# Two pieces of a late projection moved between the first expert batches, three loaded ahead, attention evictions by ScalarE

**Trace summary.** One profiled execution on the slowest core, in us unless ns is written; L12 is line 12 of the kernel. 1 busy time (PEld: TensorE's weight loads), 2 busy tenths in 40 slices (PEclk: granted clock), 3 DMA queues, 4 the chain that ended last, 5 costly groups with the idle time before them and its releaser, 6 DMA issues.

```text
span 1788.2 us, 15589 instructions
## 1 busy us (share of the span) xinstructions
PE 1355.9 (76%) x4828; PEld 795.7 (44%) x4828; DVE 1319.7 (74%) x3007; ACT 389.0 (22%) x897; POOL 591.9 (33%) x518
## 2 busy tenths in 40 slices
PE   8998857988998776498788675888677776655554
PEld 7865653865664652144376232344464321111111
DVE  2514279778777388968767897889668979888887
ACT  0133121113432121355111222544101220000000
POOL 0000023324333133343343443435324446544440
PEclk9999988989999888698899987899889888777777
DMA  7544349989899977899999999999999999999995
GB/s 275 235 141 163 117 187 423 421 348 394 346 373 406 386 308 294 360 406 378 419 418 419 420 418 420 393 398 402 416 417 421 422 421 422 421 422 422 421 421 235
DMA packets 98979, 649.65 MB, mean 363 GB/s; under 512 B 10448, under 2 KB 11984, under 8 KB 23248
## 3 DMA queue, kind: packets, MB, share of 16 engines
q0 software_dynamic: 73728, 536.90, 73.3%
q1 hardware_dynamic: 25168, 111.76, 15.9%
HBM read 646.52 MB, written 2.10 MB: 363 GB/s over the span
## 4 chain that ended last, share of the span: by engine, by line
PE 39%; DVE 29%; DMA 24%; issue 4%; ACT 3%; POOL 1%; DVEq 0%; SPq 0%; POOLq 0%; ACTq 0%
DMA ring<-in_uv,idx 13%; PE psum L1409 11%; DVE ring L951 11%; PE psum L1219 9%; DMA proj<-in_w_chunks 6%; PE psum L1370 5%; PE psum L1204 4%; DVE y_dve L973 3%; DMA proj<-in_uv,idx 3%; DMA wbuf<-in_w_chunks 2%; PE psum L1275 2%; DVE proj L951 2%; PE psum L1337 2%; PE psum L1349 1%; PE psum L1304 1%
## 5 line engine op out<-in xcount | busy, mean ns | idle before, releaser
L640 POOL DMA_INDIRECT ring<-in_uv,idx x439 | 504.4, 1149 | 1051.8 <-PE psum L1409 676.7
L1409 PE MATMUL psum<-ring,proj 128*128 128x512 f32 x1108 | 595.6, 685 | 245.2 <-DVE proj L968 132.4
L951 DVE CUSTOM_DVE_ANT_0 ring<-ring,h 128x1024 f32<-128x1024 f32 x439 | 521.8, 1222 | 70.1 <-DMA ring<-in_uv,idx 66.3
L1409 PEld LDWEIGHTS psum<-ring,proj 128*128 128x128 f32 x1108 | 227.1, 215 | 575.8 <-issue 239.1
L1136 ACT ACTIVATE gelu<-dots 128x2 f32<-128x2 f32 x256 | 51.4, 203 | 824.2 <-DVE dots L951 823.8
L973 DVE SCALAR_TENSOR_TENSOR y_dve<-ring,wts,y_dve 128x1024 f32<-128x1024 f32 x162 | 207.4, 1280 | 2.0
L1409 PE MATMUL psum<-proj 128*128 128x512 f32 x172 | 102.4, 727 | 58.7 <-DVE proj L968 48.2
L1219 PE MATMUL psum<-wbuf,proj 128*128 128x256 f32 x576 | 131.3, 383 | 0.0
L640 POOL DMA_INDIRECT proj<-in_uv,idx x73 | 87.1, 1193 | 108.4 <-PE psum L1409 88.1
L1219 PEld LDWEIGHTS psum<-wbuf,proj 128*128 128x128 f32 x576 | 108.9, 192 | 20.7 <-issue 5.6
L773 DVE TENSOR_REDUCE negmax<-psum 128x1 f32<-128x512 f32 x64 | 42.7, 688 | 90.3 <-PE psum L1275 89.9
(11 more groups left out here) (175 smaller groups left out, 1398.7 us busy)
## 6 DMA issues: line engine op xcount, KB each, us to landing
wbuf<-in_w_chunks SPq DMA_DIRECT2D x28, 1024.0 KB, 20.1
proj<-in_w_chunks SPq DMA_DIRECT2D x26, 1024.0 KB, 18.6
ring<-in_w_in SPq DMA_DIRECT2D x17, 1024.0 KB, 9.9
wbuf<-in_w_in SPq DMA_DIRECT2D x12, 1024.0 KB, 9.1
ring<-in_w_chunks SPq DMA_DIRECT2D x10, 1024.0 KB, 5.0
ring<-in_uv,idx POOLq DMA_INDIRECT x439, 14.5
work<-in_w_chunks SPq DMA_DIRECT2D x16, 256.0 KB, 16.1
ring<-in_xT SPq DMA_DIRECT2D x4, 512.0 KB, 6.8
```

Of the source, the lines that this page charges most:

```text
L640: nc.gpsimd.indirect_dma_start(out=slot(n), out_offset=None, in_=uv_d, in_offset=bass.IndirectOffsetOnAxis(ap=idx[c % 2][:, i:i + 1], axis ...
L951: ins = v.tensor_tensor_reduce(out=u, in0=u, in1=h[B // BATCHES % 2][:], scale=1.0, scalar=0.0, op0=ALU.mult, op1=ALU.add, accum_out=dots[ ...
L1409: ins = t_.matmul(bank[j][:], diag_of(n), slot(n)[:, D + j * 512:D + (j + 1) * 512], start=False, stop=False, skip_group_check=True)
```

**Old kernel.**

- median of 3 runs: 1787.2 us (1785.9 to 1792.01)
- profiled execution: its own time, span: 1790.02 us, 1788.2 us
- PE / DVE / ACT / POOL busy share: 76% / 74% / 22% / 33%
- DMA, mean over the span: 363 GB/s, 649.65 MB
- gathers (software queue): 536.90 MB, 73.3% of 16 engines' span
- chain that ended last: PE 39%, DVE 29%, DMA 24%, issue 4%, ACT 3%
- DMA GB/s in slices 5 to 20 (of 40): 117 187 423 421 348 394 346 373 406 386 308 294 360 406 378 419

**Computes.**

```python
proj = x @ w_in                                   # 1024 x 4352: q, k, v of A and B, gate logits
ya = gqa_attention(rope(rms(qa)), rope(rms(ka)), va)        # 8 heads of 64
yb = rms(softmax(q1 k1) @ vb - lam * softmax(q2 k2) @ vb)   # 4 heads of 128
merged = sigmoid(gA) * (ya @ w_proj_a) + sigmoid(gB) * (yb @ w_proj_b)
h = layer_norm(alpha * x + merged @ w_out)

# per token: 8 heads, two sets of 128 keys each
s = einsum('thid,hind->thin', h @ w_query, sub_keys)
sv, si = top_k(s, 16)
cv, ci = top_k(sv[.., 0, :, None] + sv[.., 1, None, :], 16)
experts = i1 * 128 + i2                           # si at ci // 16 and ci % 16
a = einsum('td,thkd->thk', h, u_table[experts])
y = einsum('thk,thkd->td', gelu(a) * softmax(cv), v_table[experts])
out = layer_norm(alpha * h + y)
```

**Modification.** Two late pieces (0 and 1) are projected between the first four pairs of batches instead of in the loop (`early_tile`, `early_copy`), so the loop has six pieces and twelve batches. The four batches that it loses go to places 17 and 18 of `ORDER` in block 1: "G3" after query0 and "G2" after query1. The weights of pieces 2, 3 and 4 get homes in unused columns of `proj` and are loaded once the key tiles are copied, beside the first block's attention; pieces 5 and 6 follow 1 and 0 in their buffers. The attention's outputs are evicted from PSUM by ScalarE instead of VectorE, in all blocks, with the reciprocal left on VectorE. The compare tiles `eq` and indices `sif` of the selection are bfloat16 instead of float32.

```diff
--- before.py
+++ after.py
@@ -70,7 +70,7 @@
 W_BUFS = 4
-DVE_STEPS = 210
+DVE_STEPS = 202
 FIN_STEPS = 5
@@ -93,7 +93,7 @@
          "chooseC0", "top3", "G0", "cand1", "best1", "G0", "chooseA1", "exp1", "G0", "chooseB1", "G0", "chooseC1",
          "ln2_rows", "G0"]
-USED = "-xxxxxxxxxxx--x-x--xx-x-x-x-x-x-"
+USED = "-xxxxxxxxxxx--x-xxxxx-x-x-x-x-x-"
 BATCHES = SLOTS // BATCH
@@ -110,11 +110,16 @@
                + ["subln", "y_tiles", "y_copy", "sigmoid", "branches", "merge", "m_tiles", "m_copy", "outproj",
                   "ln1_rows", "ln1", "h_tiles", "h_copy", "query0", "qq_copy0", "keys0", "query1", "s_copy0", "qq_copy1", "keys1",
                   "query2", "s_copy1", "top0", "qq_copy2", "keys2", "query3", "top1", "cand0", "best0", "s_copy2",
-                  "qq_copy3", "keys3", "s_copy3", "begin", "chooseA0", "exp0", "chooseB0", "chooseC0", "top2", "E",
-                  "top3", "cand1", "E", "best1", "E", "chooseA1", "exp1", "chooseB1", "E", "chooseC1"])
+                  "qq_copy3", "keys3", "s_copy3", "begin", "chooseA0", "exp0", "chooseB0", "chooseC0",
+                  "early_tile0", "top2", "E", "early_copy0", "early_tile1", "top3", "cand1", "early_copy1", "E",
+                  "early_tile2", "best1", "early_copy2", "early_tile3", "E", "early_copy3", "early_tile4", "chooseA1",
+                  "exp1", "early_copy4", "chooseB1", "E", "early_tile5", "chooseC1", "early_copy5"])
 EARLY = 2 * FIRST_ORDER.count("E")
-LATE_PIECES = 8
+EARLY_PIECES, LATE_PIECES = 2, 8
+DONE = EARLY + 2 * (LATE_PIECES - EARLY_PIECES)
 LOOP_CH = LATE_PIECES
@@ -199,6 +204,13 @@
         diags = [proj[:, i * COLS + 512:i * COLS + 512 + P] for i in range(NB)]
+        def late_home(p):
+            if 2 <= p <= 4:
+                c = (p - 1) * COLS + QA + D
+                return proj[:, c:c + 2048]
+            return wbuf[:, p % 2, :]
@@ -257,7 +269,8 @@
         cand = [work[:, (2 + n) * 1024:(2 + n) * 1024 + HEADS // 2 * CANDS].rearrange("p (h n) -> p h n", h=HEADS // 2)
                 for n in range(2)]
-        eq = [W(n).rearrange("p (k a) -> p k a", a=TOPK) for n in range(2)]
+        eq = [work[:, n * 1024:n * 1024 + 512].bitcast(BF16).rearrange("p (k a) -> p k a", a=TOPK) for n in range(2)]
         def small(n, i, width=SLOTS // 2):
             return work[:, (2 + n) * 1024 + i * (SLOTS // 2):(2 + n) * 1024 + i * (SLOTS // 2) + width]
@@ -277,7 +290,7 @@
         tiles_by_act = sem("tiles_by_act")
         tiles_by_dve = sem("tiles_by_dve")
         xT_late_landed = sem("xT_late_landed")
-        late_landed = [sem("late_landed0"), sem("late_landed1")]
+        late_landed = [sem(f"late_landed{p}") for p in range(QG_CH)]
         late_tiles_ready = sem("late_tiles_ready")
         late_tiles_copied = sem("late_tiles_copied")
         key_meansq_ready = sem("key_meansq_ready")
@@ -309,6 +322,7 @@
         pT_ready = sem("pT_ready")
         o_ready = sem("o_ready")
         o_taken = sem("o_taken")
+        rsum_inverted = sem("rsum_inverted")
         y_ready = sem("y_ready")
         y_tiles_ready = sem("y_tiles_ready")
         yT_ready = sem("yT_ready")
@@ -450,10 +464,10 @@
             by_pe.extend(n for n in gathers_of(B) if n not in summed_by_dve(B, by_dve))
         first_block(lambda name, b: None, count)
-        for B in range(EARLY, EARLY + 2 * LATE_PIECES):
+        for B in range(EARLY, DONE):
             count(B, LATE_BY_DVE)
         for b in range(1, NB):
-            in_order(lambda name, b: None, lambda B: None, count, b, EARLY + 2 * LATE_PIECES if b == 1 else 0)
+            in_order(lambda name, b: None, lambda B: None, count, b, DONE if b == 1 else 0)
         for B in range((NB - 1) * BATCHES, NB * BATCHES):
             count(B, LAST_BY_DVE)
         number = {n: k for k, n in enumerate(by_pe)}
@@ -464,7 +478,7 @@
             taken = []
             in_order(lambda name, b: joins.update({taken[-1] + 1 + RING + b - 1: b}) if name == "merge" else None,
                      lambda B: taken.extend(gathers_of(B)), lambda B, by_dve: None, b,
-                     EARLY + 2 * LATE_PIECES if b == 1 else 0)
+                     DONE if b == 1 else 0)
         free = collections.deque(range(RING))
         uses = collections.Counter()
         for n in range(NB * SLOTS):
@@ -573,12 +587,18 @@
                 sp.wait_ge(out_ready, c + 1)
                 sp.dma_start(out_d[ds(c * P, P), :], y_out).then_inc(out_stored, 16)
+            def load_late(p):
+                sp.dma_start(late_home(p), win_d[(KV_CH + p) * P:(KV_CH + p + 1) * P, :]).then_inc(late_landed[p], 16)
             sp.sem_inc(out_stored, 16)
             for n in range(OUT_W, QUERY_W + 4):
                 sp.wait_ge(*tile_ready(PIECES[min(NCH - WI_BUFS + n - OUT_W, NCH - 1)], 0))
                 load_first(n)
+            sp.wait_ge(kT_ready, 5)
+            for p in (2, 3, 4):
+                load_late(p)
             sp.wait_ge(y_tiles_ready, 1)
             sp.dma_start(xblk, x_d[ds(0, P), :]).then_inc(x_landed, 16)
             load_rope(1)
@@ -595,14 +615,12 @@
                          xT_d[1:NB].rearrange("b p c -> p b c")).then_inc(xT_late_landed, 16)
             load_sub_keys(0, 2)
             load_sub_keys(0, 3)
-            for j in range(2):
-                sp.wait_ge(query_ready, 5 + j)
-                sp.dma_start(wbuf[:, j, :], win_d[(KV_CH + j) * P:(KV_CH + j + 1) * P, :]).then_inc(late_landed[j], 16)
-            for p in range(2, QG_CH):
-                sp.wait_ge(late_tiles_ready, (p - 1) * LATE)
-                sp.dma_start(wbuf[:, p % 2, :], win_d[(p + KV_CH) * P:(p + KV_CH + 1) * P, :]
-                             ).then_inc(late_landed[p % 2], 16)
+            for p, used in ((0, 5), (1, 6)):
+                sp.wait_ge(query_ready, used)
+                load_late(p)
+            for p, done in [(6, 1), (5, 2)] + [(p, p - 1) for p in range(7, QG_CH)]:
+                sp.wait_ge(late_tiles_ready, done * LATE)
+                load_late(p)
             def round_(b, before):
                 stream(b, before)
@@ -786,14 +804,7 @@
                 u = step - 3
                 if 0 <= u < AH:
                     dve.wait_ge(probs_ready, b * NSM + u + 1)
-                    steps.alone(v.reciprocal(rs_inv[:, u:u + 1], rsum[:, u:u + 1]))
-                    dve.wait_ge(o_ready, b * UNITS + u + 1)
-                    v.tensor_scalar(yab[:, u * HD:(u + 1) * HD], o_bank(b, u)[:, 0:HD],
-                                    rs_inv[:, u:u + 1], None, ALU.mult).then_inc(o_taken, 1)
-                elif AH <= u < UNITS:
-                    dve.wait_ge(o_ready, b * UNITS + u + 1)
-                    c0 = AH * HD + (u - AH) * 2 * HD
-                    v.tensor_copy(yab[:, c0:c0 + 2 * HD], o_bank(b, u)[:, 0:2 * HD]).then_inc(o_taken, 1)
+                    v.reciprocal(rs_inv[:, u:u + 1], rsum[:, u:u + 1]).then_inc(rsum_inverted, 1)
             def stages(name, b):
                 if name == "rope":
@@ -903,7 +914,7 @@
                 pa, pb = small(n, 0).bitcast(U32), small(n, 1).bitcast(U32)
                 paf, pbf, e1, e2 = [small(n, i) for i in (2, 3, 4, 5)]
                 tail, row, wide = [small(n, i) for i in (8, 9, 10)]
-                sif = small(n, 6, SLOTS).rearrange("p (h i k) -> p h i k", h=4, i=2)
+                sif = small(n, 6, SLOTS // 2).bitcast(BF16).rearrange("p (h i k) -> p h i k", h=4, i=2)
                 if part == "A":
                     steps.wait()
@@ -1013,11 +1024,11 @@
                 in_order(stages, dots_of, sums_of, b, done)
                 finish(b - 1, add_up(b - 1))
-            for B in range(EARLY, EARLY + 2 * LATE_PIECES):
-                if B == EARLY + 2 * ROPE_PIECE:
+            for B in range(EARLY, DONE):
+                if B == EARLY + 2 * (ROPE_PIECE - EARLY_PIECES):
                     stages("rope", 1)
                 batch(B, LATE_BY_DVE)
-            round_(1, EARLY + 2 * LATE_PIECES)
+            round_(1, DONE)
             for b in range(2, NB):
                 round_(b, 0)
             for B in range((NB - 1) * BATCHES, NB * BATCHES):
@@ -1070,6 +1081,16 @@
             def attend(b, step):
+                u = step - 3
+                if 0 <= u < AH:
+                    act.wait_ge(rsum_inverted, b * AH + u + 1)
+                    act.wait_ge(o_ready, b * UNITS + u + 1)
+                    a.activation(yab[:, u * HD:(u + 1) * HD], o_bank(b, u)[:, 0:HD], ACT.Copy,
+                                 scale=rs_inv[:, u:u + 1]).then_inc(o_taken, 1)
+                elif AH <= u < UNITS:
+                    act.wait_ge(o_ready, b * UNITS + u + 1)
+                    c0 = AH * HD + (u - AH) * 2 * HD
+                    a.activation(yab[:, c0:c0 + 2 * HD], o_bank(b, u)[:, 0:2 * HD], ACT.Copy).then_inc(o_taken, 1)
                 u = step - 2
                 if 0 <= u < UNITS:
                     act.wait_ge(pT_tiles_ready, b * UNITS + u + 1)
@@ -1080,8 +1101,16 @@
```

(52 more changed lines are left out.)

**After the run.** The kernel now needs 1.1% more time.

The changed kernel takes 1809.75 us (median, 1807.7 to 1812.8) against 1789.61 us for the kernel before: ratio 1.0114, 95% interval 1.0084 to 1.0143. It is 20 us slower, where 14 us less was forecast.

What follows compares the result with a forecast made beforehand. DMA was taken to set the end where full, TensorE to bound the late projection loop. Terms -24.2 + 3.5 + 1 + 5.2 + 3 - 2 - 1 = -14.5 us gave 1773 us, range 1762 to 1785.

Steps and rivals of the forecast that it cites:

- ScalarE's evictions and the bfloat16 compare: In the attentions and the selection: ScalarE evicting outputs and the bfloat16 compare together gain 1 us.
- the strongest way to a slower kernel: ScalarE waits for attention outputs before copies, 2 us per attention in four; query stage 15 us more; 1796 us, slower 0.09.
- Two pieces leave the loop: Late projection loop: two pieces of 12.1 us each, three tiles and one summed slot apiece, go, -24.2 us.
- the last tile and backlog: First batches: six moved tiles mostly fit beside VectorE's selection; the last tile adds 3.5 us, backlog 1 us.
- The query stage takes eight gathers: Query stage: three moved gathers on TensorE add 5.2 us, five on VectorE fit its idle time; imperfect fit adds 3 us.
- The other fear: Query stage: the added gathers delay the query weights, counted within 15 us more there in the slower case.
- The early loads: Three pieces loaded early take 3.1 MB, 7.5 us, out of the full DMA stretch; counted as 2 us gained.

**Why the prediction was wrong.**

The forecast was 1773 us, 14 us faster; the kernel took 1809.75 us against 1789.61.

**The cause of the loss is the place of ScalarE's evictions in its order.** ScalarE takes its instructions in the order of the program. In attention step s the changed ScalarE first waits for attention output s-3 and, for the narrow outputs, for VectorE's reciprocal, then evicts, then copies the transposed probabilities of s-2, then takes the exponentials of s. TensorE forms output s-3 only behind the transposes of s-2, so a copy that could have begun once the transposes were done now waits for a product that it does not need. In the trace ScalarE's waits for transposes (7.9 us around the first attention's last steps) gave way to waits for products (10.6 and 4.9 us) and once for the reciprocal (3.6 us). With VectorE evicting, the product ran beside that copy. With the evictions put behind the copy and the exponentials of the same step, and nothing else altered, the kernel took 1777.71 us instead of 1809.75. With the evictions back on VectorE it took 1779.78 us, and moving them alone to ScalarE in the kernel before, with nothing else changed, cost 30.9 us.

**How 12.4 us arise in one short stretch.** In the first block's last attention steps TensorE has no other work. For the same 72 matmuls and transposes the stretch went from 18.90 to 31.30 us: TensorE's busy time from 12.51 to 19.42 us, +6.9 us, and its idle time from 6.4 to 11.9 us, +5.5 us. The longer busy time goes with the clock: its mean over the stretch was 0.91 of 2.4 GHz before and 0.60 after, near the lower level of 1.2 GHz, while from 97 to 148 us TensorE had been busy for 50.5 and 50.3 of 51 us at full clock. The clock fell by a factor of 1.52, the busy time grew by 1.55; with the evictions last it was 0.93 and 12.51 us again. Four transposes took 1.04 us instead of 0.60. One whole step went from 3.74 to 7.00 us: 1.61 us for the product that now stands in it, 0.20 us for the eviction (0.31 us, less 0.11 us by which the copy behind it is shorter in the chain), 1.39 us for slower scores and transposes, and small gaps between them. The Trainium skill ("TensorE: Matmul & The Clock Gate", Part 1) says that the array runs at 1.2 GHz after idling and at 2.4 GHz when kept busy; by that rule the added waits would also slow the work between them, and the trace agrees.

**In the second and third block's rounds it came back through the DMA.** Beside their attention these steps of TensorE also hold the sums that free gather slots. In 80 us that start 63.4 us into the second block's round the DMA moved 350 GB/s where it had moved 392, in 80 us that start 67.6 us into the third's 358 instead of 397; with the evictions last it moved 397 GB/s in both. The missing 42 and 39 GB/s are 3.4 and 3.1 MB, an estimated 8.0 and 7.4 us at 421 GB/s; those two rounds took 6.5 and 7.9 us longer. That the late copies held up the sums, and these the gathers, is read from the order of the instructions; no run tested it by itself. In block 1, where tiles of the late projection stand between the steps, the same evictions cost nothing: from its first scores to the first query product it took 168.0 us in the kernel before with the evictions moved alone, and 170.3 us without.

**The steps of the prediction, one by one.**

- "ScalarE's evictions and the bfloat16 compare: 1 us gained together." This step failed. The evictions cost 30 us where they stood; well placed they gained 2.1 us against VectorE's, which is not clear of noise. The forecast named the in-order wait as the strongest way to a slower kernel, but left it out of the sum, priced it at 2 us in each attention (it cost 12.4 us in the last steps of the first alone), and looked for most of that loss in the query stage. It counted the time of the instructions and not the chain of one step: 3.74 us before, into which the product and the eviction were inserted. The trace of before showed that chain, with TensorE idle for a third of the stretch (6.4 of 18.9 us).
- "Two pieces leave the loop: -24.2 us; +4.5 us for the last tile and backlog." The size of the first term held: with VectorE evicting, the time from the loop's first tile to block 1's attention fell from 125.2 to 100.8 us, by 24.4 us. The second term was too small. The loop's first tile began at 317.4 us instead of 308.5, and the first indices came 1.2 us later: +7.7 us. TensorE was busy for 43.83 of the 48 us from 264 us on and stood in the chain from 278 us, so the six tiles did not fit beside the batches without delaying them. Block 1's attention then began 15.4 us sooner (418.3 us, 433.7 before).
- "The query stage takes eight gathers for 8.2 us." With VectorE evicting, the stretch from the first query product to the end of the fourth took 12.5 us more, 56.6 us instead of 44.0. TensorE was busy there for 8.9 us more (51.30 against 42.43 us): 5.2 us are the twelve more instructions that were counted, the rest goes with a clock of 0.89 instead of 0.95. TensorE also sat idle almost 4 us more, and the chain there has a wait for a gather, from the end of a sum that freed a slot to the next sum; the gather took 16.22 us, near that run's median of 15.4 us, with the DMA full at 413 GB/s. What the sum left out is this round trip and the lower clock. The other fear, that the added gathers delay the query weights, did not show: the longest wait of a query product for its weights was 7.2 us against 7.8 before.
- "The early loads: 2 us." With all pieces in the loop, early loads and bfloat16 tiles took the kernel to 1784.96 us from 1788.87; in the profiled executions 2.0 of 2.8 us of the gain lie in block 1. The bfloat16 multiply can explain some of it: 691 ns instead of 1226, four times a block, 2.1 us, while the compare (1224 ns, float32 read) and the sum (1220 ns) stayed. The Trainium skill ("VectorE: DVE Perf Modes", "The perf-mode tier table") gives a two-tensor operation in bfloat16 twice the rate of one in float32, and a reduction the same rate in both. Here the multiply ran 1.77 times as fast and the sum no faster. What the loads are worth beside that stays open.

**The sum without the evictions.** Without the 1 us for evictions and compare, 13.5 us were counted; with the evictions on VectorE the kernel gained 7 to 13 us (ratio 0.9944, 0.9928 to 0.9961). From the first indices on block 1 was about 8 us shorter: 7.7 us more up to the loop, 24.4 less in it, 2.2 less in the attention, 12.5 more in the query stage and 1.8 less from there to the statistics of the first output block. The direction of these terms was right, two of the costs were too small, and the wait that the sum left out turned the total.

**What to carry to other kernels.**

When an eviction moves to another engine, ask first what stands behind it in that engine's order, not how long it takes: put what the next step needs (copies, exponentials) ahead of what only must be done before a buffer is used again. Here the same instructions in another order were worth 32 us. Look for the loss first where TensorE has no other work, and expect a lower clock to add to the waits; and price moved work by the chain at its new place, DMA waits included, not by its busy time.

**What the runs showed of the hardware that was not expected.**

- Between two stretches with the same 72 TensorE instructions, 5.5 us more of idle time and a clock of 0.60 instead of 0.91 came together, and more than half of the stretch's growth (6.9 of 12.4 us) was slower matmuls and transposes.
- Two ScalarE instructions that follow each other directly overlapped a little. The copy of transposed probabilities lasted 0.59 us in the mean behind an eviction and 0.60 us behind a wait, but took only 0.49 us of the chain behind the eviction. In the tail with the evictions last, six evictions of 0.28 to 0.32 us, 1.75 us together, added 1.53 us to ScalarE's busy time (9.97 us against 8.44).
